# In-projection of a hybrid encoder layer: the squares of x of seven blocks are added up on GpSimd in fp32, one product with ones per block in place of eight

## The diff under test

GpSimd no longer squares. ScalarE squares all eight chunks of every block, in two halves of four, during the first two tiles of the block before (for block 1 during the last two tiles of block 0, as before). GpSimd adds the eight tiles of squares into one fp32 tile, three additions after the first half and four after the second, each waiting for the one before, the last one writing bf16. TensorE then makes one product with ones for blocks 1 to 7. Block 0 keeps its eight products.

```diff
--- before.py
+++ after.py
@@ -262,6 +262,9 @@
     A3 = Place(nc, g0, y0_at)
     wsq = [A3.take(f"wsq{c}", 768, F32) for c in range(8)]
 
+    sum_x = T(nc, "sumx", 512, F32, pt_at)
+    sum_xb = T(nc, "sumxb", 512, BF16, pt_at + 2048)
+
     wsf = [T(nc, f"wsf{c}", 512, F32, r0 + c // 2 * 8256 + c % 2 * 2048) for c in range(8)]
     wsg = [T(nc, f"wsg{c}", 512, F32, r0 + c // 2 * 8256 + 4160 + c % 2 * 2048) for c in range(8)]
 
@@ -470,13 +473,22 @@
             e.wait_ge(s_winf, 8)
             x_load(1)
 
-            def squares(blk):
-
-                e.wait_ge(d_xT[blk % 3], 16 * ((blk - 1) // 3 + 1))
-                e.wait_ge(s_ssq, blk)
-                for c in range(4, 8):
-                    i_ = square(sqx.c(c * 512, (c + 1) * 512), xT[blk % 3].c(c * 512, (c + 1) * 512))
-                i_.then_inc(s_sqp, 1)
+            def squares(blk, half):
+
+                if blk == 1 and half == 0:
+
+                    e.wait_ge(s_winq, 8)
+                e.wait_ge(s_sqx, 2 * blk + half + 1)
+                if half == 0:
+                    q.on(e.tensor_tensor(out=sum_x.full(), in0=sqx.c(0, 512), in1=sqx.c(512, 1024), op=ALU.add))
+                for c in (2, 3) if half == 0 else (4, 5, 6):
+                    e.wait_ge(q.sem, q.n)
+                    q.on(e.tensor_tensor(out=sum_x.full(), in0=sum_x.full(), in1=sqx.c(c * 512, (c + 1) * 512), op=ALU.add))
+                if half:
+
+                    e.wait_ge(s_ssq, blk)
+                    e.wait_ge(q.sem, q.n)
+                    e.tensor_tensor(out=sum_xb.full(), in0=sum_x.full(), in1=sqx.c(7 * 512, 8 * 512), op=ALU.add).then_inc(s_sqp, 1)
 
             def rotate(t):
 
@@ -507,10 +519,10 @@
 
             for t in range(32):
                 blk, i = t // 4, t % 4
-                if 4 <= blk < 7 and i == 1:
-                    squares(blk + 1)
                 if own(blk):
                     rotate(t)
+                if blk < 7 and (i in (0, 1) if blk else i >= 2):
+                    squares(blk + 1, i % 2)
                 if t == 1:
                     x_load(2)
                 if t == 3:
@@ -641,11 +653,13 @@
 
             def ssq(blk):
 
-                e.wait_ge(s_sqx, blk + 1)
-                if blk >= 5:
-                    e.wait_ge(s_sqp, blk - 4)
                 if blk:
+                    e.wait_ge(s_sqp, blk)
                     e.wait_ge(s_col, blk)
+
+                    mm(PS(6, 0, [[1, 512]]), ones.full(), sum_xb.full(), True, True).then_inc(s_ssq, 1)
+                    return
+                e.wait_ge(s_sqx, 2)
                 for c in range(8):
                     i_ = mm(PS(6, 0, [[1, 512]]), ones.full(), sqx.c(c * 512, (c + 1) * 512), c == 0, c == 7)
                 i_.then_inc(s_ssq, 1)
@@ -962,11 +976,14 @@
                     e.wait_ge(d_x0[half], 16)
                 elif half == 0:
                     e.wait_ge(d_xT[blk % 3], 16 * ((blk - 1) // 3 + 1))
-                    e.wait_ge(s_ssq, blk)
+
+                    if blk == 1:
+                        e.wait_ge(s_ssq, 1)
+                    else:
+                        e.wait_ge(s_sqp, blk - 1)
                 for c in range(4 * half, 4 * half + 4):
                     i_ = act(sqx.c(c * 512, (c + 1) * 512), xT[blk % 3].c(c * 512, (c + 1) * 512), AF.Square)
-                if half or blk >= 5:
-                    i_.then_inc(s_sqx, 1)
+                i_.then_inc(s_sqx, 1)
 
             def logs(blk):
 
@@ -995,10 +1012,8 @@
 
                     e.wait_ge(s_qr, t - 1)
                 act(sqb[k].c(so, 640), PS(b0, 0, [[1, 640 - so]]), AF.Square).then_inc(s_sq, 1)
-                if 1 <= blk < 4 and i >= 2:
-                    squares(blk + 1, i - 2)
-                elif 4 <= blk < 7 and i == 1:
-                    squares(blk + 1, 0)
+                if 1 <= blk < 7 and i < 2:
+                    squares(blk + 1, i)
                 e.wait_ge(s_col, blk + 1)
                 act(VX[blk].v(i * 192, [[128, 2], [1, 64]]), PS(b0, vo, [[64, 2], [1, 64]]), AF.Copy,
                     scale=colS[blk % 2].c(i, i + 1)).then_inc(s_vx, 1)
```

## The computation

```python
def rms_norm(x, g):
    xf = x.astype(jnp.float32)
    y = xf * lax.rsqrt(jnp.mean(xf * xf, axis=-1, keepdims=True) + NORM_EPS)
    return (y * g.astype(jnp.float32)).astype(x.dtype)

hn = rms_norm(h, mix_norm[l])          # h: (4, 4096, 1024)
z = hn @ w_in[l]                       # 1024 -> 1792
q, k, v, xr, xg = jnp.split(z, [...])  # attention part and recurrent part
# then: q/k norm and rotary, attention, conv + RG-LRU, out-projection, MLP, gate, final norm
```

## Baseline

| what | value |
|---|---|
| time, median of 3 (lowest) | 1491.71 us (1490.52) |
| the profiled execution: time, span | 1488.43 us, 1486.9 us |
| TensorE, ScalarE, VectorE, GpSimd busy over the span | 86%, 66%, 44%, 22% |
| 90 to 150 us (blocks 1 to 3): PE, DVE, ACT, POOL busy, of 60 us | 60.00, 50.53, 29.92, 35.94 us |
| 150 to 210 us (blocks 4 to 7): PE, DVE, ACT, POOL busy, of 60 us | 56.21, 44.71, 36.05, 29.73 us |
| granted TensorE clock, 90 to 150, 150 to 180, 180 to 210 us | 1.00, 0.94, 1.00 |
| load of one block of x, GpSimd's queue, issue to landing | 11.9 us |
| GpSimd, a 128x512 fp32 operation (`sqn<-H`, later stage) | 1039 ns |

### One profiled run, no edit

The page is one execution under the profiler, slowest core; times in us unless marked ns, Lnnn a source line. Parts: engine busy times, 40 slices in busy tenths (PEclk is TensorE's granted clock), DMA queues, the critical chain, the costliest instruction groups (busy, mean ns, idle before and its releaser), DMA issues.

```text
span 1486.9 us, 20667 instructions; the slowest of 8 cores (1484.3 to 1486.9 us)
## 1 busy us (share of the span) xinstructions
PE 1284.9 (86%) x6159; PEld 519.9 (35%) x6159; DVE 648.9 (44%) x882; ACT 983.1 (66%) x1262; POOL 329.7 (22%) x333
## 2 busy tenths in 40 slices
PE   2899998565377779999997999999799999999995
PEld 1455553221022223333332333333233333344442
DVE  2588763888932212323216332221633312365226
ACT  4445558978999997776666777666678776443204
POOL 1455441111011104000225400112540001140014
PEclk9899999778599999999999999999999999999998
DMA  8624479999500241222221242422124242236431
GB/s 212 105 36 64 72 86 114 113 108 111 65 1 1 59 140 63 88 85 86 102 97 58 64 142 85 154 102 85 58 65 138 73 142 92 96 130 197 162 142 57
DMA packets 45176, 143.06 MB, mean 96 GB/s; under 512 B 13456, under 2 KB 22800, under 8 KB 34192
## 3 DMA queue, kind: packets, MB, share of 16 engines
q1 hardware_dynamic: 32480, 110.29, 22.0%
q0 software_dynamic: 12592, 31.46, 17.8%
HBM read 164.81 MB, written 29.36 MB: 131 GB/s over the span
## 4 chain that ended last, share of the span: by engine, by line
PE 67%; ACT 14%; issue 8%; DVE 7%; DMA 2%; POOL 1%; DVEq 0%; ACTq 0%; SPq 0%; POOLq 0%
PE ps L639 67%; ACT PT L942 8%; ACT lr L942 2%; ACT L949 1%; DVE H L1248 1%; ACT la L942 1%; DMA xT<-xT 1%; DMA tabS<-ropeS 1%; DVE HF L1427 1%; ACT y L942 1%; DVE gz L1248 0%; POOL sqn L453 0%; POOL sumb L581 0%; ACT GX L942 0%; DVE gz L1242 0%
## 5 line engine op out<-in xcount | busy, mean ns | idle before, releaser
L942 ACT ACTIVATE PT<-ps,misc 128x1024 bf16<-128x1024 f32 x512 | 538.2, 1111 | 112.8 <-PE ps L639 112.4
L639 PE MATMUL ps<-PT,VX 128*128 128x512 bf16 x1024 | 273.6, 391 | 7.6 <-DVE y L1467 7.6
L639 PE MATMUL ps<-AT,ring 128*128 128x512 bf16 x1024 | 232.4, 379 | 0.0
L639 PE MATMUL ps<-QT,KT 64*128 64x512 bf16 x1024 | 172.3, 390 | 64.4 <-ACT PT L942 58.9
L639 PE MATMUL ps<-hb,ring 128*128 128x512 bf16 x960 | 223.5, 379 | 1.7 <-DVE gz L1242 1.0
L1242 DVE TENSOR_TENSOR AT<-rl 128x512 bf16<-128x512 f32 x128 | 88.9, 696 | 223.6 <-ACT rl L942 223.4
L1242 DVE TENSOR_TENSOR gz<-ps,rr 128x512 f32<-128x512 f32 x64 | 44.3, 692 | 268.0 <-PE ps L639 266.0
L942 ACT ACTIVATE rl<-ps 128x512 f32<-128x512 f32 x128 | 76.3, 596 | 103.2 <-PE ps L639 97.7
L639 PEld LDWEIGHTS ps<-AT,ring 128*128 128x128 bf16 x1024 | 100.2, 98 | 120.8
L639 PEld LDWEIGHTS ps<-PT,VX 128*128 128x128 bf16 x1024 | 80.4, 98 | 168.1 <-issue 109.7
L639 PEld LDWEIGHTS ps<-hb,ring 128*128 128x128 bf16 x960 | 93.7, 98 | 116.2 <-issue 4.3
(11 more groups left out here) (134 smaller groups left out, 1441.9 us busy)
## 6 DMA issues: line engine op xcount, KB each, us to landing
ring<-wbf SPq DMA_DIRECT2D x80, 1024.0 KB, 6.0
wbf<-wst POOLq DMA_DIRECT2D x20, 1024.0 KB, 102.0
H<-xT SPq DMA_DIRECT2D x4, 2048.0 KB, 15.0
xT<-xT POOLq DMA_DIRECT2D x7, 1024.0 KB, 11.9
out<-H SPq DMA_DIRECT2D x24, 256.0 KB, 8.8
wsq<-w_in SPq DMA_DIRECT2D x8, 384.0 KB, 8.1
wsf<-w_in SPq DMA_DIRECT2D x8, 256.0 KB, 8.2
wsg<-w_in SPq DMA_DIRECT2D x8, 256.0 KB, 8.5
```

The costliest lines, as they stand in the source:

```text
L639: return e.matmul(out, lhsT=lhsT, rhs=rhs, start=start, stop=stop)
L942: return e.activation(out=out, in_=in_, func=func, **kw)
```

## Measured

The kernel now needs 1.2% more time.

The changed kernel takes 1508.16 us (median of 4 runs, 1507.49 to 1508.78), against 1491.12 us for the kernel before in the same series: a ratio of 1.0119, 95% interval 1.0099 to 1.0139, or about 17.7 us more. The forecast was 1488 us with a range of 1480 to 1497 us.

What follows compares the result with a forecast made beforehand. TensorE was taken to bound the in-projection from 60 to 155 us. Gains and losses summed as 4.5 - 1 - 1 = 2.5 us or somewhat more, against 1491 us: 1488 us, range 1480 to 1497 us.

Steps and rivals of the forecast that it cites:

- 49 dropped products: In-projection, blocks 1 to 7: 49 of 56 TensorE products go, 1.5 us per block, 10.4 us in all.
- Blocks 2 to 4: In-projection, where TensorE never waits and GpSimd has room: the dropped products' time is collected, 4.5 us gained.
- room: GpSimd in blocks 2 to 4: seven additions at about 1.05 us fill 7.4 us of a 28 us block.
- Block 1: Additions between the last rotations end about 2 us after TensorE asks: its 1.5 us lost, perhaps 1 us more.
- From block 4's sum to the convolution: Late in-projection: blocks 4 to 6 last only 13 to 17 us; blocks 5 to 7 put at 1 us lost.
- late loads of x: Blocks 6 and 7: loads issued behind additions; strongest way to slower, ScalarE stopped 6 us each, 12 us lost, 1498 us.
- an end to VectorE's stall: At 158.96 us GpSimd's run of four squares goes, beside which VectorE stood for 4.54 us; counted against the losses.
- The saved products of the late blocks: Blocks 5 to 7: products give 4.5 us on paper, not collected, because late loads make ScalarE hold up VectorE.

## Looking back

### Why the prediction was wrong

**The main cause.** GpSimd's seven serial fp32 additions per block cost about 22 us, more than the roughly 10 us that 49 dropped products could save, of which only 4 us show even when the additions hardly disturb. With five of the seven left out and all else kept, the kernel took 0.9974 times the time before, in place of 1.0119. With ScalarE's squares at their new places, none on GpSimd, no additions and all eight products, it took 0.9999. So ScalarE's share of the squares doesn't explain the loss, and the prediction's 1488 us against 1508.16 us measured comes down to what a busy GpSimd does to its neighbours.

**Blocks 2 to 4: a gain of 4.5 us forecast, 2.1 us measured.** The forecast compared GpSimd's total (7.4 us of additions in a block of 28 us) with the block's length, and called that room. What mattered was when the last addition ends: behind two rotations, a load and two halves of squares. TensorE waited 0.4 to 0.7 us for it. From the sum of block 2 to that of block 3 it was 27.61 us, and on to that of block 4 27.33 us, in place of 28.14 us: 0.53 and 0.81 us gained, not 1.5 us. Block 2, whose sum was waited for as long as that of block 4 (0.41 and 0.42 us), is put at 0.81 us too, an estimate. The price of the products was right: with all seven additions made but the sum handed on before the last three, the same stretch took 26.63 us. What was mis-sized was an addition, 1.15 to 1.20 us and 1.3 us from start to start, where 1.05 us was taken from a square, which reads one tile twice. The trace of the kernel before had the better row: in a later stage GpSimd already adds up squares in such a chain (`sumh<-sumh,sqn`, 128x512 fp32, 42 times), 1.27 us each (median). By the Trainium skill (GPSIMD Engine Reference, section "Elementwise — side-by-side cycle accounting") a two-input operation on GpSimd takes about 2.6 cycles per element; at its 1.2 GHz that makes an estimate of 1.11 us for 512 columns, and the trace's 1.15 us agrees.

**Block 1: a loss of about 1 us forecast beside its unsaved products, about 7 us measured.** The forecast had seen that the additions stand between the last rotations of block 0. But it took the sum to be 2 us late, and TensorE waited 5.5 us for it: the first half's three additions stood ahead of the last rotation, which began at 62.63 us and not at 58.27 us, and that rotation stood ahead of the four additions of the second half. And it left out what follows on an idle TensorE: the next eight products took 3.41 us, not 1.89 us. With block 1 alone summed by TensorE again, the kernel took 1.0073 times the time before in place of 1.0119, 0.46% or 7 us less.

**From block 4's sum to the convolution: about half a microsecond gained by the forecast (1.5 us in block 4, 1 us lost in blocks 5 to 7), 10.5 us lost by measurement.** (Block 4's own product is counted here and in the 4.5 us above.) This is the step that failed most. The forecast took blocks 4 to 6 to last 13 to 17 us; they lasted 18.2, 13.6 and 14.9 us, the first with VectorE's stall in it. Two things were put on the account, late loads of x and an end to VectorE's stall. The loads did leave 10 to 15 us later, but ScalarE waited 0.2 us for them; issued ahead of the additions, they left the time unchanged (1.0123). The stall was credited as if nothing took the place of the four squares. The row for it, 4.54 us in which VectorE stood beside them, was the warning: a run of GpSimd operations holds up VectorE's operations on two tiles, and the change put seven additions a block where four squares had been. That one stall did go, but others came. Over what they take undisturbed, VectorE's 128x128 rotation operations in that stretch took 6.9 us before the change, 10.4 us after it, and 0.4 us with two additions in place of seven. One such multiplication took 1.93 us when it ran into an addition, and 0.29 us beside an idle GpSimd. The Trainium skill says why (SBUF — State Buffer, section "Who interferes with whom"): VectorE and GpSimd share a pair of ports under an exclusive lock, a VectorE instruction with two inputs in SBUF contends with a GpSimd instruction that reads SBUF, and the one that comes second blocks until the first has finished. The traces agree, and show more: VectorE's held-up operations end within 0.2 us of the end of a GpSimd operation, but in the kernel before one was held up over four squares in a row, 4.79 us. The transposes then come late, and TensorE waits for them: from the first product for block 4's sum to the convolution it waited 14.2 us in place of 5.2 us, of which 2.3 us are for the sum itself. That this is GpSimd's occupancy and not a late sum is shown by the kernel with all seven additions whose sum is handed on before the last three: nothing waited for the sum in that stretch, and it still took 73.8 us, where it took 61.1 us with two additions. That the way from there leads over VectorE is read from the traces; no run took VectorE's stalls away and kept the additions.

**What wasn't in the sum at all: TensorE's clock.** Behind the waits at the end of block 4 and of block 6 the granted clock was 0.50 and 0.52 for 10 us each, where the kernel before had 1.00 but for one short stretch. Worked out from the durations of the same products at either level, that is 8.7 us in blocks 5 and 7, against 1.3 us before. So the stretch nearly adds up, for the slowest cores of the two traces: 6.0 us of products saved, 9.0 us of waits and 7.4 us of lower clock added, 10.4 us, against 11.1 us seen between the two. That the idle time brings the lower clock is supported by a run with 36 products more in that stretch, put where TensorE waited: it was 3.0 us shorter in spite of 7.7 us more work, while its waits fell by only 5.4 us. How much of the 7.4 us each single wait brings wasn't tried.

**The saved products of the late blocks.** The forecast gave blocks 5 to 7 nothing of the 4.5 us that their products cost, and put that on the load and ScalarE. That they would not be collected held, but by luck, for it held for another reason: also with two additions a block, where ScalarE never waited for a load and VectorE was all but undisturbed, nothing of them was collected. From block 4's sum to the convolution that kernel took 61.1 us, and the one with all eight products and no additions 60.3 us on the same chip, though 6.0 us of products lie between them. TensorE's wait for the logarithm behind the single product (4.6 us for 0.4 us) is most of what the trace shows. Whether another order around it would give that back wasn't tried.

### What to carry to other kernels

Work moved off the busiest engine onto an idle one is paid where it is handed over: ask when the last link of its serial chain ends, not how much of the block it fills. A run of GpSimd operations beside a VectorE that takes two operands from SBUF holds up VectorE and everybody who waits for it; a stall seen there before the change is a price list for it. Work saved on an engine is worth something only where that engine sets the pace: here it paid in full up to block 4 and not at all behind it. And on TensorE a wait can cost more than its length, because the products behind it can run at half speed.

### What the runs showed of the hardware that I had not expected

- Short waits were followed by the lower clock: TensorE was busy 10.20 of 14 us from 160 to 174 us, with waits of 0.58, 0.75, 1.27 and 1.28 us up to 174.09 us, and then had a granted clock of 0.50 from 174 to 184 us.
- A dependent chain on GpSimd runs at 1.30 us per addition of 128x512 fp32, of which 1.15 us are the operation.
- An operation of VectorE on 128x128 elements took 0.29 us alone; one that met GpSimd's additions took up to 2.92 us (in the kernel that hands on the sum early), and one that met four squares in a row 4.79 us (in the kernel before). Beside the issue of a load alone it took 0.29 us (with two additions a block).
